# A hybrid decoder step on one core: banks read by quarters behind the third dot, the last eight rows in other banks, pages issued unit by unit

**Profile.** One profiled execution on the slowest core, in us unless ns is written; L12 is line 12 of the kernel. 1 busy time (PEld: TensorE's weight loads), 2 busy tenths in 40 slices (PEclk: granted clock), 3 DMA queues, 4 the chain that ended last, 5 costly groups with the idle time before them and its releaser, 6 DMA issues.

```text
span 1992.4 us, 27851 instructions
## 1 busy us (share of the span) xinstructions
PE 1481.0 (74%) x9567; PEld 831.0 (42%) x9567; DVE 1259.6 (63%) x3407; ACT 760.9 (38%) x2179; POOL 779.9 (39%) x676
## 2 busy tenths in 40 slices
PE   7867686778599879778478688748889685866632
PEld 4746543446255534456124356425445241423100
DVE  1656787955887889747966547862464644443754
ACT  1421445742644557622355532231222322242322
POOL 0001233423334434423533324754655767432532
PEclk9989887889699987889868989978899778776856
DMA  9986999989999999999998999898899999999996
GB/s 394 359 315 257 419 414 403 418 338 414 405 398 420 354 418 386 380 412 417 421 418 365 420 383 413 314 408 286 326 405 376 327 406 332 400 408 396 390 415 263
DMA packets 133399, 756.73 MB, mean 380 GB/s; under 512 B 17166, under 2 KB 36526, under 8 KB 47234
## 3 DMA queue, kind: packets, MB, share of 16 engines
q0 software_dynamic: 82432, 578.86, 72.2%
q1 hardware_dynamic: 50827, 176.10, 22.9%
HBM read 750.19 MB, written 9.29 MB: 381 GB/s over the span
## 4 chain that ended last, share of the span: by engine, by line
PE 32%; DMA 18%; DVE 14%; issue 8%; POOL 7%; ACT 7%; another core or an unknown queue 2%; SPq 0%; POOLq 0%; ACTq 0%; DVEq 0%
PE bank L1458 12%; DMA expert_rows<-in_expert_uv,expert_index 11%; DVE expert_rows L2740 5%; POOL weight_units L2783 4%; PE bank L1203 3%; PE bank L1187 3%; POOL expert_rows L2779 3%; PE bank L857 2%; PE bank L1331 2%; DMA weight_units<-in_peer_q_units 2%; DMA gate_or_shift_and_scale<-mod_dram 2%; PE bank L794 2%; PE bank L1123 1%; ACT stage_room L1791 1%
## 5 line engine op out<-in xcount | busy, mean ns | idle before, releaser
L2779 POOL DMA_INDIRECT expert_rows<-in_expert_uv,expert_index x544 | 636.1, 1169 | 1138.2 <-PE bank L1458 793.6
L2740 DVE CUSTOM_DVE_ANT_0 expert_rows<-expert_rows,h_rows 128x1024 f32<-128x1024 f32 x544 | 660.5, 1222 | 341.6 <-DMA expert_rows<-in_expert_uv,expert_index 311.5
L1458 PE MATMUL bank<-expert_rows,weight_diagonals 64*64 64x512 f32 x4096 | 598.7, 702 | 135.7 <-ACT weight_diagonals L2040 111.6
L2020 ACT ACTIVATE group_gelu<-group_dots 128x2 f32<-128x2 f32 x272 | 55.0, 202 | 741.1 <-DVE group_dots L2740 665.9
L1458 PEld LDWEIGHTS bank<-expert_rows,weight_diagonals 64*64 64x64 f32 x4096 | 152.4, 150 | 425.4 <-issue 238.6
L2040 ACT ACTIVATE weight_diagonals<-consts_sb,group_weights 128x64 f32<-128x64 f32 (+1 forms) x544 | 158.1, 338 | 17.0 <-ACT group_weights L2030 0.4
L1203 PE MATMUL bank<-stage_room,weight_units 128*128 128x128 f32 x1024 | 128.9, 284 | 9.3 <-DMA weight_units<-in_peer_q_units 3.9
L1203 PEld LDWEIGHTS bank<-stage_room,weight_units 128*128 128x128 f32 x1024 | 121.7, 198 | 32.7 <-issue 24.3
L2030 ACT ACTIVATE group_weights<-group_gelu,expert_gate 128x1 f32<-128x1 f32 x544 | 130.5, 287 | 9.5
L2217 DVE SCALAR_TENSOR_TENSOR conv_out<-stage_room,small_weights,conv_out 128x128 f32<-128x128 f32 (+1 forms) x360 | 95.5, 311 | 0.0
L2020 ACT ACT_TABLE_LOAD x74 | 94.9, 1283 | 1.3
(11 more groups left out here) (386 smaller groups left out, 1939.0 us busy)
## 6 DMA issues: line engine op xcount, KB each, us to landing
weight_units<-in_peer_q_units SPq DMA_DIRECT2D x40, 1024.0 KB
weight_units<-in_w_in_units SPq DMA_DIRECT2D x23, 1024.0 KB
weight_units<-in_w_out_units SPq DMA_DIRECT2D x19, 1024.0 KB
weight_units<-in_w_ada_units SPq DMA_DIRECT2D x13, 1024.0 KB
expert_rows<-in_expert_uv,expert_index POOLq DMA_INDIRECT x544
weight_units<-in_w_units SPq DMA_DIRECT2D x8, 1024.0 KB
expert_rows<-in_w_ada_units SPq DMA_DIRECT2D x7, 1024.0 KB, 11.4
gate_or_shift_and_scale<-mod_dram SPq DMA_DIRECT2D x11, 512.0 KB
```

The source lines that it names most:

```text
L1458: last = mm(e.bank[2 * a + c][o * HD:(o + 1) * HD, :], e.diag[ps, m % (NG * GR)], e.ring[ps, m % RING, cs], start=first, stop=final)
L2020: do(e.act_v[:, p], e.dots[:, p], ACT.Gelu_apprx_tanh).then_inc(e.s_gelu, 1)
L2740: vec.tensor_tensor_reduce(out=row, in0=row, in1=e.h2[:, i % 2], scale=1.0, scalar=0.0, op0=ALU.mult, op1=ALU.add, accum_out=e.dots[:, q % ...
L2779: pool.indirect_dma_start(e.ring[:, n % RING], None, e.io["expert_uv"], bass.IndirectOffsetOnAxis(ap=e.eidx[:, i % 2, j:j + 1], axis=0)).t ...
```

**Timings so far.**

| what | value |
|---|---|
| time, median of 3 (lowest to highest) | 1973.96 us (1973.25 to 1978.27) |
| profiled execution, its own time | 1994.17 us |
| its span | 1992.4 us |
| busy: PE, DVE, POOL, ACT | 74%, 63%, 39%, 38% |
| DMA queue of the row and page gathers, queue of SyncE: share of 16 engines | 72.2%, 22.9% |
| moved | 756.73 MB, mean 380 GB/s |

**Reference program.**

```python
def nsa_sample(q, gates, kc_raw, vc_raw, ks, vs, kw, vw, cache_cmp, cache_sel, cache_win, page_table, lp, rel_bias):
    past_cmp = cache_cmp[page_table].reshape(Bd, past, 2, N_KV, HEAD_DIM)
    past_sel = cache_sel[page_table].reshape(Bd, past, 2, N_KV, HEAD_DIM)
    kc, kc_end = compress_branch(jnp.concatenate([past_cmp[:, :, 0], kc_raw], axis=1), lp, 0)
    vc, _ = compress_branch(jnp.concatenate([past_cmp[:, :, 1], vc_raw], axis=1), lp, 1)
    ...

def peer(h, lp):                       # per block xb of tokens
        q = (xb @ q_w).reshape(PEER_BLOCK, PEER_HEADS, 2, PEER_DQ // 2)
        ...                            # top 16 of each half, top 16 of their sums
        eidx = jnp.take_along_axis(cidx, pos, axis=-1)
        g = jax.nn.softmax(top_s, axis=-1)
        u = eu[eidx]
        v = ev[eidx]
        a = jax.nn.gelu(jnp.einsum('td,thkd->thk', xb, u).astype(jnp.float32))
        return jnp.einsum('thk,thkd->td', (g * a).astype(v.dtype), v)

def layer(x, c, conv_hist, lp, rel_bias, cache):
    h = rms_norm(x, lp['norm1']) * (1 + sc1) + sh1
    ...                                # in-projection, attention, convolution, out-projection
    x = x + gt1 * mix
    h2 = rms_norm(x, lp['norm2']) * (1 + sc2) + sh2
    x = x + gt2 * peer(h2, lp)
    return x, attn_state, conv_state
```

**Change tried.** It has four parts. At a tile's end the bank reads by VectorE come after the third dot of the next tile instead of the fifth, each quarter after its own copy by ScalarE; the gate and the residual stay behind the fifth dot. In the sample tile the matmuls of the last eight rows go to banks 2 and 3, two rows at a time; what the other rows left in banks 0 and 1 is copied, summed and gated in the gaps between the last dots, and the output is stored in two halves. GpSimd's pages are given rows unit by unit, at most two pages a row over all units. SyncE issues the second compression weights and the convolution history ahead of the fifth unit of pages instead of ahead of the third, and the sample's bias ahead of the seventh.

```diff
+LAST = 8
 def pool_pages(e):
-    due = {}
+    due, row = {}, 0
     for j, key in enumerate(e.units):
         if key[0] in PAGE_KINDS:
-            freed = next(r for r, k in enumerate(e.before) if k > e.freed_at[e.unit_before[j]])
-            for n, page in enumerate(pages_of(key)[-POOL_PAGES[key[0]]:]):
-                due.setdefault(freed + 5 + n // PAGES_A_ROW, []).append((j, *page))
+            row = max(row, 5 + next(r for r, k in enumerate(e.before) if k > e.freed_at[e.unit_before[j]]))
+            for page in pages_of(key)[-POOL_PAGES[key[0]]:]:
+                if len(due.get(row, ())) == PAGES_A_ROW:
+                    row += 1
+                due.setdefault(row, []).append((j, *page))
     return due
...
     for i in range(TILES):
-        step = 2 if i < PT else QUART
         end = FIRST[i] + heads(i) * TK
-        for n in range(FIRST[i], end, step):
+        steps = [(n, 2) for n in range(FIRST[i], end, 2)]
+        if i == PT:
+            steps = [(n, QUART) for n in range(FIRST[i], end - LAST, QUART)] + [(n, 2) for n in range(end - LAST, end, 2)]
+        for n, step in steps:
...
-                    else:
+                    elif n < end - LAST:
                         last = mm(e.bank[c][o * NS:(o + 1) * NS, :], e.diag[:, m % (NG * GR), 0:NS],
                                   e.ring[:, m % RING, cs], start=first, stop=final)
+                    else:
+                        last = mm(e.bank[2 + c][0:NS, :], e.diag[:, m % (NG * GR), 0:NS],
+                                  e.ring[:, m % RING, cs], start=m == end - LAST, stop=m == end - 1)
...
     def first_half(i):
-        act.wait_ge(e.s_v, FIRST[i] + heads(i) * TK)
+        act.wait_ge(e.s_v, FIRST[i] + heads(i) * TK - (LAST if i == PT else 0))
...
-                last = nc.scalar.copy(e.ysum[a * HD:a * HD + r, c * 512:(c + 1) * 512], e.bank[2 * a + c][0:r, :])
-        last.then_inc(e.s_yh, 1)
+                nc.scalar.copy(e.ysum[a * HD:a * HD + r, c * 512:(c + 1) * 512], e.bank[2 * a + c][0:r, :]
+                               ).then_inc(e.s_yh, 1)
...
+        if GR * q == ROWS - LAST:
+            first_half(PT)
     slots.finish()
-    first_half(PT)
...
+    def banks_read(i):
+        for a in range(2):
+            rs = slice(a * HD, (a + 1) * HD)
+            for c in range(2):
+                cs = slice(c * 512, (c + 1) * 512)
+                dve.wait_ge(e.s_yh, 4 * i + 2 * a + c + 1)
+                last = vec.tensor_tensor(e.ysum[rs, cs], e.ysum[rs, cs], e.bank[2 * a + c][HD:P, :], ALU.add)
+        last.then_inc(e.s_ye, 1)
+
+    def sample_out():
+        r = NS
+        y, x = e.ysum[0:r], e.xr[PT][0:r]
+        yield
+        dve.wait_ge(e.s_yh, 4 * PT + 2)
+        for b in range(1, QUART):
+            for c in range(2):
+                cs = slice(c * 512, (c + 1) * 512)
+                last = vec.tensor_tensor(y[:, cs], y[:, cs], e.bank[c][b * NS:(b + 1) * NS, :], ALU.add)
+            link(last)
+            yield
+        dve.wait_ge(e.s_gl, 16 * (1 + NB))
+        link(vec.tensor_tensor(y, y, e.g2[0:r], ALU.mult))
+        yield
+        link(vec.tensor_tensor(x, x, y, ALU.add))
+        yield
+        dve.wait_ge(e.s_v, ROWS)
+        for c in range(2):
+            cs = slice(c * 512, (c + 1) * 512)
+            link(vec.tensor_tensor(y[:, cs], e.bank[2 + c][0:r, :], e.g2[0:r, cs], ALU.mult))
+            vec.tensor_tensor(x[:, cs], x[:, cs], y[:, cs], ALU.add).then_inc(e.s_y, 1)
...
+        if i >= 1 and n == FIRST[i] + 2:
+            banks_read(i - 1)
         if i >= 1 and n == FIRST[i] + 4:
             tile_out(i - 1)
+        if n >= ROWS - LAST + 1:
+            next(last_out, None)
     slots.finish()
-    tile_out(PT)
+    for _ in last_out:
+        pass
...
+        for c in range(2):
+            cs = slice(c * 512, (c + 1) * 512)
+            sp.wait_ge(e.s_y, PT + c + 1)
+            sp.dma_start(io["y_sample"].rearrange("b t d -> (b t) d")[:, cs], e.xr[PT][0:NS, cs]).then_inc(e.s_yo, 16)
...
-        if key == ("pages", 0, 2):
+        if key == ("pages", 1, 0):
             sp.wait_ge(e.s_rt, 2 * PT)
             load_w1(1)
             sp.dma_start(e.cs, io["conv_history"]).then_inc(e.s_hist, 16)
+        if key == ("pages", 1, 2):
             prod.wait(sp, ("o", PT - 1, H - 1))
             sp.dma_start(e.bias_s, io["bias_sample"][:, 0:PAST + WIN]).then_inc(e.s_sb, 16)
```

More of the change, by code:

```diff
@@ L1450, in pe_program @@
                 pe.wait_ge(e.s_buf[m % RING], 16 * (m // RING + 1))
-            first, final = n == FIRST[i], n + step == end
+            first, final = n == FIRST[i], n + step == (end if i < PT else end - LAST)
             for c in range(2):
@@ L2710, in tile_out @@
     def tile_out(i):
         r = rows(i)
[L2712 to L2725, removed]
@@ L2726, in tile_out @@
-        last.then_inc(e.s_ye, 1)
         dve.wait_ge(e.s_ye, i + 1)
-        dve.wait_ge(e.s_gl, 16 if i < PT else 16 * (1 + NB))
+        dve.wait_ge(e.s_gl, 16)
         link(vec.tensor_tensor(e.ysum[0:r], e.ysum[0:r], e.g2[0:r], ALU.mult))
         vec.tensor_tensor(e.xr[i][0:r], e.xr[i][0:r], e.ysum[0:r], ALU.add).then_inc(e.s_y, 1)
+    last_out = sample_out()
     for n in range(ROWS):
@@ L2889, in store_y @@
     def store_y(i):
-        sp.wait_ge(e.s_y, i + 1)
-        dst = io["y_prompt"][0, i * P:(i + 1) * P, :] if i < PT else io["y_sample"].rearrange("b t d -> (b t) d")
-        sp.dma_start(dst, e.xr[i][0:rows(i)]).then_inc(e.s_yo, 16)
+        if i < PT:
+            sp.wait_ge(e.s_y, i + 1)
+            sp.dma_start(io["y_prompt"][0, i * P:(i + 1) * P, :], e.xr[i][0:P]).then_inc(e.s_yo, 16)
+            return
+        for c in range(2):
+            cs = slice(c * 512, (c + 1) * 512)
+            sp.wait_ge(e.s_y, PT + c + 1)
+            sp.dma_start(io["y_sample"].rearrange("b t d -> (b t) d")[:, cs], e.xr[PT][0:NS, cs]).then_inc(e.s_yo, 16)
     def load_w1(kv):
@@ L3016, in sp_program @@
     store_y(PT)
-    sp.wait_ge(e.s_yo, 16 * TILES)
+    sp.wait_ge(e.s_yo, 16 * (PT + 2))
     sp.wait_ge(e.s_zo, 16 * e.z_stores[PT])
```

**Effect.** The kernel now needs 1.3% less time.

| kernel | median us of four (lowest to highest) | ratio to the kernel before | 95% interval |
|---|---|---|---|
| before | 1974.59 (1973.25 to 1978.27) | 1 | |
| changed | 1953.13 (1942.65 to 1956.37) | 0.9874 | 0.9836 to 0.9911 |

The changed kernel is 21 us faster by the medians and 25 us by the ratio (18 to 32 us by its interval). Its profiled execution has a span of 1949.4 us.

The account below looks back on a forecast made before the run. The prediction took transfers to bound the kernel nearly everywhere and counted idle DMA time given back: 11, 4, 6 and 0 to 1 us, summing to 21 us. It forecast 1953 us, range 1941 to 1966.

Parts of the forecast that it names:

- the first mechanism: SyncE's wait for the last prompt tile's routing delays the third unit of pages, so TensorE stands still and transfers idle later.
- the hold-up in SyncE's queue: Before the third and fourth units of pages: issuing the second compression weights two units later gives 11 us.
- the bunched pages: GpSimd's pages, six to one row, lose 7 us of transfers from 1260 to 1280; two a row give 4 us.
- the end: Sample tile's last matmuls, copies, sums and passes: some 6.7 us less, perhaps 0.6 us lost, so 6 us.
- the bank reads: At four tile starts, earlier reads free TensorE by some microseconds, but rows in flight cover that: 0 to 1 us.
- something more behind: Unsized loss of transfers after the stretch with DMA share 0.79, added to its 8.4 us within the 11 us term.
- VectorE's part: At the end, the change leaves about 2.6 us of VectorE work.
- rows in flight cover that: At four tile starts, rows already in flight cover TensorE's wait, leaving the earlier bank reads 0 to 1 us.

**Why the prediction was right, and which of its terms were wrong.**

The time was right (1953 us forecast, 1953.13 measured) and so was the first mechanism, but three of the terms were mis-sized and it was luck that their errors cancelled. The forecast was 11 us for the hold-up in SyncE's queue, 4 for the bunched pages, 6 for the end and 0 to 1 for the bank reads. The first, the third and the fourth part brought about 20, 5 and 20 us when each was put alone on the kernel before; leaving the spread pages out of the changed kernel brought 12 us more, so that term is about -12.

**The cause.** The kernel is faster because TensorE, which works in a fixed order, no longer stands still, or stands still for less time, at two kinds of place, and behind these stand-stills the transfers had run idle, since no buffer of the ring came free for the next row. One is the third unit of cached pages, which SyncE loaded only after it had waited for the last prompt tile's routing: with SyncE's new order alone the kernel took 0.9897 of its time (interval 0.9835 to 0.9960), about 20 us less, and with the wait put off by a single unit the same, 0.9898 (0.9865 to 0.9931). The other is the start of a tile, whose first matmul waits for the banks to be read: with the earlier bank reads alone it took 0.9900 (0.9873 to 0.9926), about 20 us less as well. Spreading GpSimd's pages works the other way: without that part the changed kernel took 0.9814 (0.9786 to 0.9841), with it 0.9874 (0.9836 to 0.9911).

**The hold-up in SyncE's queue, forecast at 11 us.** The mechanism held, the size did not. The prediction counted the idle transfers of one stretch (a DMA share of 0.79 over 40 us, 8.4 us) "and something more behind". The share stayed at 0.84 and 0.92 over the next 70 us as well, which is 4.8 + 3.2 us more, 16 us in all. Here the stand-still of one engine was paid for later and over a longer time: during it the share was still 1.04, from what had been issued before.

**The bunched pages, forecast at 4 us.** This is the term that had the wrong sign. Spread alone, the pages raised the share from 1260 to 1280 us from 0.65 to 0.87, and the kernel took 1.0034 of its time (0.9999 to 1.0070): TensorE still waited 20.8 us at the third unit. Whether the early transfers gained nothing at all is open: in the one trace of that kernel the stretch from the second to the third tile's bank reads took 426.0 us, less than the 438.3 of the kernel before, so a gain there and a loss elsewhere are possible too. In the changed kernel the spread pages cost about 12 us by the two ratios (roughly 3 to 21 us by their intervals). The loss lies elsewhere than where the prediction looked: between the third and the fourth tile's bank reads, 421.4 us with the spread pages and 408.6 without, where TensorE idled 32.9 us in place of 24.0 at the selected keys' units. All five kernels with the spread pages took 417 to 421 us there; those without took 409 to 417, but the kernel before 422. The rule counts pages over all units, so a late unit pushes those after it; that this is the reason was argued from the code and not isolated.

**The end, forecast at 6 us.** The new end alone took 0.9973 (0.9937 to 1.0010), about 5 us, and by the traces it is 4.9: from the start of the last dot to the end of the span it is 11.1 us in all five kernels that have it and 16.1 to 16.3 us in the six others. The prediction had half the matmuls take half the time. Eight of them took 3.62 us, as long as sixteen before, and they did so at twice the granted clock: 1.00 (2.4 GHz), after 8 us in which TensorE was busy for 6.21, where the sixteen ran at 0.50 (1.2 GHz), after 8 us with 2.54 busy. So the fewer matmuls saved nothing, and without the higher clock they would have cost more, about 7.2 us by an estimate that lets the time go with the clock (the prompt tiles' groups of sixteen took 3.69 us at 0.50 and 1.95 us at 1.00). The sixteen are four rows that write four different groups of 32 partitions; one of them lasted 1.06 us, so all sixteen fit into 3.64 us only side by side. The eight are two rows that write the same 32 partitions. The page "TensorEngine Tiling (Array Packing)" of the Trainium skill says under "Key Properties" that tiles of the array operate independently, so that different ones work in parallel. By that, four rows in four tiles would cost what one row costs in one tile at the same clock, and the trace agrees: four took 3.64 us at 0.50, and one is 1.81 us at 1.00, or 3.62 us at 0.50 by the same estimate. The term came out near all the same, because VectorE's part, 2.7 us in place of 6.4, was right, and the last dots were delayed by 0.2 us only, where the prediction took 0.6.

**The bank reads, forecast at 0 to 1 us.** This step failed: "rows in flight cover that" was read from the fourth tile's end. Behind the first tile GpSimd had waited 12.08 us for a buffer and the transfers lost 5 us, behind the second 6 us; behind the third nothing (a share of 1.0), though TensorE waited 6.6 us for the bank reads there as well. With the reads after the third dot the losses are 0 and 2 us in the changed kernel, and next to nothing with the earlier reads alone (shares of 0.98 and more). These idle transfers explain about 11 of the 20 us that the earlier reads alone brought; the start times of the bank reads in the traces show 7 to 8 us between the first two tiles' ends and some 7 us in the next stretch. That is the low end of the interval (15 to 25 us); whether there is more, and where, is open.

**Why the parts do not add.** The product of the three helpful parts measured alone is 0.9897 x 0.9900 x 0.9973 = 0.977, about 45 us; together, without the spread pages, they brought 37 us. The intervals allow either a plain sum or an overlap of some 8 us. The step from there to the 25 us that the changed kernel gained by its ratio is the spread pages. Taken out of the changed kernel, though, two of the parts look much smaller than alone: with SyncE's old order put back it took 0.9899 of the time of the kernel before (0.9827 to 0.9972), and with the bank reads put back behind the fifth dot 0.9899 too (0.9862 to 0.9936), each only about 5 us slower than the changed kernel. The intervals leave room for some 20 and 15 us. In the traces the old order still costs 15 us between the second and the third tile's bank reads (424.4 us in place of 409.6), and the late reads 6 us between the first and the second. What each part is worth beside the others, with the spread pages in, stays open.

**What to carry to other kernels.**

In an engine's in-order queue, a wait that only a later user needs belongs right before that user's load: here one position in the queue was worth 1%. When work waits at several similar places, read the idle share behind each of them before calling one covered; the place that was looked at was the one that cost nothing. A kernel that lands on its forecast is no proof of the parts: take each of them out, since one of four cost about 12 us here and leaving it out is the better kernel. And two groups of matmuls can be compared only with the granted clock beside them: here half the work took the same time at twice the clock.

**What the runs showed of the hardware that was not expected.**

A gather costs GpSimd the same for 64 KB as for 1 MB. A row and a page of the changed kernel, next to each other in its timeline:

```profile
1243.16 0.95 POOL L2812 DMA_INDIRECT expert_rows<-in_expert_uv,expert_index  x1 [0.30 <-issue]
1244.41 0.94 POOL L2816 DMA_INDIRECT weight_units<-in_cmp_keys,page_rows  x1 [0.30 <-issue]
```

Each takes some 0.95 us (the median of both kinds in this trace) and 0.30 us up to the next, 1.25 us in all. At 64 KB each, back-to-back page gathers supply only about 50 GB/s of the 420 GB/s that the transfers reach elsewhere, so 24 pages keep GpSimd for at least 30 us whatever rows they stand at; spreading them moves this and removes none of it.

The denser end of the changed kernel also ran at a higher clock. Its last matmuls had a granted clock of 1.00 in all five kernels with the new end and 0.50 to 0.54 in the six with the old one; by the estimate above they would have taken about 7.2 us at 0.50.
